# Constant matmuls behind the statistic at three boundaries, and pair sums of the cross projection's late squares

**Profile.** How to read it: one execution, slowest core, us unless ns; L and a number is a source line. 1 busy time by engine, 2 the same in 40 slices (tenths; PEclk the granted TensorE clock), 3 DMA queues, 4 the chain that set the end, 5 groups by cost and what they waited for, 6 DMA issues and landing times.

```text
span 1961.7 us, 24115 instructions
## 1 busy us (share of the span) xinstructions
PE 1890.3 (96%) x9162; PEld 1533.1 (78%) x9162; DVE 987.4 (50%) x1369; ACT 728.8 (37%) x1212; POOL 212.7 (11%) x214
## 2 busy tenths in 40 slices
PE   8999999999999999999999999998999999999996
PEld 6785577887888888867888788887788868888885
DVE  5957946543644343566633366333564263344344
ACT  4126855434423132441124411244453353223232
POOL 0410021000330000003310033101200000000000
PEclk9999999999999999999999999999999999999998
DMA  4320024312233332323332033311341223332321
GB/s 159 88 95 12 1 91 144 120 33 86 76 97 97 96 96 86 98 75 86 97 96 76 26 94 97 99 52 59 113 154 62 64 66 97 97 96 87 98 95 53
DMA packets 85656, 167.34 MB, mean 85 GB/s; under 512 B 5568, under 2 KB 5696, under 8 KB 85312
## 3 DMA queue, kind: packets, MB, share of 16 engines
q1 hardware_dynamic: 85568, 166.15, 27.5%
HBM read 164.03 MB, written 2.10 MB: 85 GB/s over the span
## 4 chain that ended last, share of the span: by engine, by line
PE 87%; DVE 6%; ACT 4%; issue 2%; POOL 1%; DMA 0%; SPq 0%; ACTq 0%; POOLq 0%; DVEq 0%
PE ps L1420 76%; PE ps L1444 2%; DVE half L970 1%; PE ps L1479 1%; PE ps L1654 1%; DVE w_lo L926 1%; PE ps L1523 1%; DVE small L1126 1%; PE ps L1646 1%; PE ps L1517 1%; ACT w_hi L575 1%; PE ps L1404 1%; PE ps L1599 1%; PE ps L1584 1%; PE ps L1593 1%
## 5 line engine op out<-in xcount | busy, mean ns | idle before, releaser
L926 DVE TENSOR_TENSOR w_lo<-raw,w_hi 128x1024 fp32r<-128x1024 f32 x304 | 377.2, 1241 | 739.5 <-ACT w_hi L575 737.8
L575 ACT ACTIVATE w_hi<-raw 128x1024 fp32r<-128x1024 f32 x304 | 321.6, 1058 | 907.2 <-PE ps L1420 901.5
L1420 PE MATMUL ps<-act_hi,w_lo 128*128 128x512 f32 x1392 | 547.5, 393 | 5.5 <-DVE w_lo L926 4.0
L1420 PE MATMUL ps<-act_lo,w_hi 128*128 128x512 f32 x1408 | 548.9, 391 | 0.0
L1420 PE MATMUL ps<-act_hi,w_hi 128*128 128x512 f32 x1392 | 542.0, 389 | 0.0
L1420 PEld LDWEIGHTS ps<-act_hi,w_lo 128*128 128x128 f32 x1392 | 261.7, 188 | 63.7 <-DVE w_lo L926 5.7
L1420 PEld LDWEIGHTS ps<-act_lo,w_hi 128*128 128x128 f32 x1408 | 266.6, 189 | 57.2 <-issue 1.9
L1420 PEld LDWEIGHTS ps<-act_hi,w_hi 128*128 128x128 f32 x1392 | 261.6, 188 | 55.0
L1420 PE MATMUL ps<-ff_hi,w_lo 128*128 128x512 f32 x512 | 201.7, 394 | 0.0
L1420 PE MATMUL ps<-ff_lo,w_hi 128*128 128x512 f32 x512 | 201.7, 394 | 0.0
L1420 PE MATMUL ps<-ff_hi,w_hi 128*128 128x512 f32 x512 | 201.7, 394 | 0.0
(11 more groups left out here) (163 smaller groups left out, 2052.0 us busy)
## 6 DMA issues: line engine op xcount, KB each, us to landing
raw<-in_db_w_qkv SPq DMA_DIRECT2D x72, 512.0 KB, 3.7
raw<-in_w_up SPq DMA_DIRECT2D x64, 512.0 KB, 3.8
raw<-in_w_down SPq DMA_DIRECT2D x64, 512.0 KB, 3.7
raw<-in_xa_wkv SPq DMA_DIRECT2D x32, 512.0 KB, 3.8
raw<-in_da_w_qkv SPq DMA_DIRECT2D x24, 512.0 KB, 3.7
raw<-in_xa_wq SPq DMA_DIRECT2D x16, 512.0 KB, 4.5
raw<-in_xa_wo SPq DMA_DIRECT2D x16, 512.0 KB, 3.7
raw<-in_da_w_o SPq DMA_DIRECT2D x8, 512.0 KB, 3.7
```

The costliest lines, as they stand in the source:

```text
L575: nc.scalar.activation(w_hi[:, g % 2], raw[:, g % 4], ACT.Copy).then_inc(w_hi_ready, 1)
L926: nc.vector.tensor_tensor(w_lo[:, g % 2], raw[:, g % 4], w_hi[:, g % 2].bitcast(f32), ALU.subtract).then_inc(w_lo_ready, 1)
L1420: last = nc.tensor.matmul(ps[:, s + m, 0:width], left, right, start=(k == 0 and n == 0 and not early), stop=(k == KT - 1 and n == 2))
```

**Timings so far.**

- median of 3 runs: 1963.16 us (1961.39 to 1963.42)
- the profiled execution's own time: 1963.4 us
- its span: 1961.7 us
- granted TensorE clock, mean: 0.989
- TensorE busy: 1890.3 us (96%)
- VectorE busy: 987.4 us (50%)
- ScalarE busy: 728.8 us (37%)
- GpSimd busy: 212.7 us (11%)

**Task.**

```python
def rms_norm(x, g):
    xf = x.astype(jnp.float32)
    y = xf * lax.rsqrt(jnp.mean(xf * xf, axis=-1, keepdims=True) + NORM_EPS)
    return (y * g.astype(jnp.float32)).astype(x.dtype)
...
    for i in range(DEPTH):
        ...
        x = x + rms_norm(mix, mix_post_g[i])
        h = rms_norm(x, xa_pre_g[i])
        x = x + rms_norm(memory_cross_attention(h, mem, mem_g[i], xa_wq[i], xa_wkv[i], xa_wo[i]), xa_post_g[i])
        h = rms_norm(x, ffn_pre_g[i])
        x = x + rms_norm(squared_relu_mlp(h, w_up[i], w_down[i]), ffn_post_g[i])
```

**Modification.**

`keep_clock` issues 16 matmuls of `ones` with `ident` into a bank that the next unit overwrites; it is called behind the statistic of the cross projection in both layers, and behind that of the MLP in layer 0. In the cross projection's second unit, VectorE adds squares 4 and 5, and 6 and 7, in pairs, ahead of the next unit's second weight split. The statistic's matmul of the first four squares (summed by GpSimd) is issued inside the unit, before its third weight pair, and two matmuls of the pair sums stand behind the unit, in place of five matmuls.

```diff
+WARM_MATMULS = 16
...
+        sq_paired = sem("sq_paired")
...
-                for n in range(2):
-                    unit(UNITS[f"xo{layer}"] + n)
+
+                def square_pairs(m):
+                    if m % 2:
+                        dve.wait_ge(sq_ready, KT * STATS[f"xa{layer}"] + 5 + m)
+                        nc.vector.tensor_tensor(sq[:, 4 + m, :], sq[:, 3 + m, :], sq[:, 4 + m, :],
+                                                ALU.add).then_inc(sq_paired, 1)
+
+                unit(UNITS[f"xo{layer}"])
+                unit(UNITS[f"xo{layer}"] + 1, square_pairs, second=4)
...
+            def keep_clock(u):
+
+                for n in range(WARM_MATMULS):
+                    nc.tensor.matmul(ps[:, 4 * (u % 2), 0:P], ones[:, :], ident[:, :], start=True, stop=True)
+
+            def statistic_begins(name):
+
+                v = STAT_BEFORE[name]
+                pe.wait_ge(bank_out[v % 2], 4 * (v // 2))
+                pe.wait_ge(sq_summed, summed(name))
+                nc.tensor.matmul(ps[:, stat_bank(name), :], ones[:, :], sq[:, 0, :], start=True, stop=False)
+
+            def statistic_ends(name, layer):
+
+                for n, k in enumerate((5, 7)):
+                    pe.wait_ge(sq_paired, 2 * layer + n + 1)
+                    last = nc.tensor.matmul(ps[:, stat_bank(name), :], ones[:, :], sq[:, k, :],
+                                            start=False, stop=(k == KT - 1))
+                last.then_inc(stat_done, 1)
...
-                unit(xo + 1, act_hi, act_lo, SPLITS[f"xo{layer}"])
-                statistic(f"xa{layer}")
+                unit(xo + 1, act_hi, act_lo, SPLITS[f"xo{layer}"],
+                     before_pair={2: lambda: statistic_begins(f"xa{layer}")})
+                statistic_ends(f"xa{layer}", layer)
+                keep_clock(UNITS[f"ff{layer}"])
...
                 statistic(f"ff{layer}")
+                if layer == 0:
+                    keep_clock(UNITS["qkv1a"])
```

**Estimate beforehand.** The prediction took TensorE (96% busy) to bound the kernel and summed 2 x (1.05 + 1.2) + 0.3 = 4.8 us of gain, so 1958.4 us, range 1955.8 to 1961.8.

**Effect.** Change in run time: -0.19%.

| | before | after |
|---|---|---|
| median | 1963.13 us (1960.16 to 1964.99, 20 runs) | 1959.03 us (1956.24 to 1962.13, 20 runs) |
| span of the profiled execution | 1961.7 us | 1958.8 us |
| granted TensorE clock, mean | 0.989 | 0.993 |
| TensorE / VectorE busy | 1890.3 / 987.4 us | 1894.5 / 990.4 us |

After to before is 0.9981, 95% interval 0.9974 to 0.9987: faster by 2.5 to 5.1 us, 3.7 us in the middle. The medians lie 4.1 us apart. The ratios in this document leave out two executions at a far lower granted clock, both of the kernel with the pair sums alone (2368.15 us at 0.749 and 2187.38 us at 0.815).

The account below looks back on a forecast made before the run.

Parts of the forecast that it names:

- A shorter statistic: Behind the cross projection's last matmul, twice: root after the unit's old end 3.4 where 4.5 us stood; gain 1.05 us each.
- The constant matmuls keep the clock: In the gap before the next unit: 32 passes fill 4.0 us free and keep the clock at 2.4 GHz.
- An overrun of 0.4 us: Constant matmuls in the gap: 32 passes at about 0.137 make 4.4 us against 4.0 free; the excess hides in slack.
- 1.2 us of clock at each cross boundary: Unit behind the cross projection: of 3 us lost at half rate, 1.2 return, limited by VectorE's seventh tile.
- 0.3 us at the layer boundary: Clock gain at the layer boundary: about 0.3 us, since TensorE already almost waits there for VectorE.
- The way to a slower kernel: Constant passes in the gaps cost about 0.29 us each without overlapping, 9.2 us in 4.0; about 1975 us; slower 0.06.

**Why the prediction was right, and which of its terms were too large.**

The forecast was 1958.4 us, 4.8 us under the kernel before, as 2 x (1.05 for a shorter statistic + 1.2 for the clock) + 0.3 for the clock at the layer boundary. The median came to 1959.03 us, and the ratio says 3.7 us less (2.5 to 5.1).

The main cause of the gain is at the two cross boundaries: the root starts 0.91 us earlier at each, and the unit behind it takes 27.6 us instead of, in the profiled execution of before, 28.5 us, because TensorE no longer works at half rate after its gap. That makes 3.7 us, and the layer boundary adds nothing. Both halves repeat: the stretch from the root of the norm before to that of the cross projection took 110.8 us at all six cross boundaries with the old statistic and 109.8 to 109.9 at all ten with the shorter one, and the clock held at all nine boundaries with constant matmuls and fell at all fifteen without.

- **A shorter statistic, put at 1.05 us each: held, measured 0.91.** From the start of the unit's last matmul to the root it takes 2.96 us after 4.73, and the matmul moved into the unit costs 0.86. The shortfall is in the handovers: the last square ended 0.79 us behind the unit's last pass (478.95 against 478.16) and not 0.7, and the last matmul took 1.16 us to the root and not 1.11. The pair sums alone gave the same 2.96 us, so this part owes nothing to the clock.
- **The constant matmuls keep the clock: held.** With them alone the granted clock was 1.00 over all three boundaries, and no slow matmul followed. Without them all fifteen boundaries of five traces had a spell at half rate behind the gap. The Trainium skill's page "TensorE: Matmul & The Clock Gate", section "What's actually happening", says that the clock has two levels, that the low one is the default, and that activity releases it. The trace agrees: matmuls stood 0.43 us apart in the spell and 0.227 outside it, and work whose result nobody reads was enough to hold the high level.
- **An overrun of 0.4 us, hidden in slack: there was none.** The 32 passes took 3.73 us and not 4.4, since they stood about 0.11 us apart ((3.73 - 0.27) / 31) and not 0.137. The 0.137 was misread: it is an eighth of the 1.1 us that eight passes of the attention take together, and that stretch holds a first distance of 0.21 us and the listed 0.275 us of the last; from the second on they start 0.11 us apart as well (at 211.38, 211.49 and 211.60). TensorE then still waited 0.23 us for the tile.
- **1.2 us of clock at each cross boundary: the right limit, but too large.** That VectorE's seventh tile caps the gain was shown: the wait of 0.76 us for it appeared with the constants, and with VectorE's sums of squares left out the wait went and the unit took 26.2 us. The gain measured 0.95 and 0.88 all the same. The forecast took the whole time between the tile's end and TensorE's last 24 matmuls of the unit for slack: 1.20 us at the first cross boundary, 1.15 at the second. The tile came as expected behind the root (21.15 us to the start of its operation, 21.14 before), but TensorE started 0.14 us after its end (502.79 to 502.93), and took 5.55 us for the last 24 matmuls instead of 24 x 0.227 = 5.45. These 0.24 us the forecast had not counted, and without them 0.96 and 0.91 us are left.
- **0.3 us at the layer boundary: the step that failed.** It measured 0.01 us. The kernel before already took 27.61 us there, which is VectorE's floor. Counted up to the tile's end, the slack there was 0.26 us (872.81 to 873.07, 24 x 0.227 before the statistic at 878.52), and the same 0.24 us goes off it. TensorE started on the tile 0.14 us after its end in the kernel before as well:

```profile
872.06 0.74 DVE L1022 SCALAR_TENSOR_TENSOR act_lo<-x_sb,gain,act_hi 128x512 fp32r<-128x512 f32 x1
...
872.95 0.47 PE L1420 MATMUL ps<-act_hi,w_lo 128*128 128x512 f32 x1
```

What TensorE lost at half rate (a spell of 3.3 us) had been absorbed by a supply that it would have waited for anyway.

- **What the sum took for granted: that every run has the 6 us spell of the trace read.** It has not. In a second trace of the unchanged kernel the cross boundaries took 28.22 and 27.60 us, with spells of 5.6 and 3.0 us. Over the two traces of before the clock was worth (28.54 + 28.50 + 28.22 + 27.60) / 4 - 27.6 = 0.6 us for each cross boundary, so 2 x (0.91 + 0.6) = 3.0 us in all, at the lower side of the measured interval. Two traces are few; how the spells spread over many runs was not measured. The trace that the forecast was read from had the two longest spells of all, and the traces account for 3.0 to 3.7 of the 4.8 us forecast. That the median still came within 0.7 us of the forecast is in part luck.
- **The way to a slower kernel**, constants at 0.29 us for each pass and 1975 us, did not come about: 0.275 us is the listed length of one, but they overlap.

Each part alone was too small for the timing: the constants alone gave a ratio of 0.9997 (0.9988 to 1.0005), the pair sums alone 0.9993 (0.9984 to 1.0002). The two shortfalls make 2.0 us together, against 3.7 for the whole change, which these intervals allow. That the two add up rests on the stages of the traces, and on the whole change being clear of 1.

**What to carry to other kernels.**

A clock that falls in a gap costs only what the engines feeding TensorE cannot hide: before pricing it, compare TensorE's start on each late tile with the moment that tile was ready. Take off what the handover costs (here 0.24 us); the gain is the smaller of what is left and the time lost at half rate. Here spells of up to 3.3 us at half rate were free. Leaving five additions out of VectorE's work was worth 1.4 us for each boundary once the clock was held, more than the clock itself; the sums are needed, so this bounds what moving them elsewhere could give. Where an effect hangs on a spell whose length varies, read it from more than one trace of the kernel before.

**What the runs showed of the hardware.**

- After the same idle time (3.8 us), the spell at half rate lasted 2.9 to 6.0 us in 15 gaps of five traces (7 to 15 slow weight loads), and sometimes began only 0.6 to 0.8 us after TensorE had resumed (in the kernel before, first matmul at 854.67, first slow weight load at 855.45). The section "What's actually happening" of the Trainium skill's page "TensorE: Matmul & The Clock Gate" reports such a run-to-run spread for a kernel's start (6, 11 or 14 slow matmuls); the traces here show it in the middle of a kernel.
- The passes of the constant fp32 matmuls, 128 columns each, stood 0.11 us apart, though each weight load is listed with 0.19 and each pass with 0.275 us. Those of the attention also stood 0.11 us apart.
- A stretch outside the change, around layer 1's memory statistic, took 71.6 us in four traces, with a granted clock of 1.00, 72.8 us in one (0.98) and 74.3 to 74.4 us in three (0.95), whatever the kernel.
